# Reordering the first 60 microseconds: parameter loads on SyncE's queue behind the first weight tiles, norm vectors spread by TensorE, chunks 0 and 1 interleaved by token tile

## The edit

Gain and offset of the first norm are no longer broadcast to 128 partitions by transfers of 512 KB each. They arrive as four rows of 512, TensorE multiplies each by a column of ones into one bank of `psA`, and ScalarE copies the banks to `lnin_g` and `lnin_b`. The parameter transfers go from ScalarE's queue to SyncE's, behind weight tile 3; x tiles 2 and 3 go behind weight tile 0. The first square root's table is loaded by an activation that doesn't wait for data. On TensorE the units of 24 matmuls of chunks 0 and 1 alternate by token tile, and the hooks 1 to 8 move two half chunks later.

```diff
@@ sync
-        for t in range(TT):
+        def load_x(t):
             sp.dma_start(xt[:, t, :], x_tiles[t]).then_inc(x_in[t], 16)
+        def load_params():
...
+            sp.dma_start(bias_raw[:, 512:768], a["b_down"][0].rearrange("e (q c) -> (e q) c", c=256)).then_inc(bias_in, 16)
+        load_x(0)
+        load_x(1)
...
+            if c == 0:
+                load_x(2)
+                load_x(3)
+            if c == RAW - 1:
+                load_params()
@@ gpsimd
+        g.memset(ones[:], 1.0).then_inc(ones_ready, 1)
@@ scalar
-        act.dma_start(lnin_g[:], bcast(a["ln_in_g"])).then_inc(lnin_in, 16)
-        act.dma_start(lnin_b[:], bcast(a["ln_in_b"])).then_inc(lnin_in, 16)
+        act.dma_start(ln_rows[0:33:32, :], a["ln_in_g"].rearrange("(n c) -> n c", c=512)).then_inc(lnin_in, 16)
+        act.dma_start(ln_rows[64:97:32, :], a["ln_in_b"].rearrange("(n c) -> n c", c=512)).then_inc(lnin_in, 16)
...
         act.wait_ge(eps_ready, 1)
+        s_.activation(warm, eps_c, ACT.Sqrt)
+        act.wait_ge(lnin_spread, 1)
+        s_.copy(lnin_g[:], psA[:, 0:2, :].rearrange("p b c -> p (b c)")).then_inc(lnin_ready, 1)
+        s_.copy(lnin_b[:], psA[:, 2:4, :].rearrange("p b c -> p (b c)")).then_inc(lnin_ready, 1)
         std(0)
-        act.dma_start(sm_raw[:, :, 0:RANK], w_in[:, :, C_LOW:C_LOW + RANK]).then_inc(small_in, 16)
...
-        act.dma_start(bias_raw[:, 512:768], a["b_down"][0].rearrange("e (q c) -> (e q) c", c=256)).then_inc(bias_in, 16)
-        for t in range(TT):
-            if t + 1 < TT:
-                std(t + 1)
-            h_hi(t)
-            if t == 0:
-                dense_hi(0)
+        std(1)
+        dense_hi(0)
+        h_hi(0)
+        std(2)
         dense_hi(1)
+        h_hi(1)
+        std(3)
+        h_hi(2)
+        h_hi(3)
@@ vector
-        for t in range(TT + 1):
...
-        h_lo(TT - 1)
+        x_stats(0)
+        x_stats(1)
+        dve.wait_ge(lnin_ready, 2)
+        x_apply(0)
+        dense_lo(0)
+        x_stats(2)
+        h_lo(0)
+        x_apply(1)
         dense_lo(1)
+        x_stats(3)
+        h_lo(1)
+        x_apply(2)
+        h_lo(2)
+        x_apply(3)
+        h_lo(3)
@@ tensor
+        pe.wait_ge(ones_ready, 1)
+        pe.wait_ge(lnin_in, 32)
+        for b in range(4):
+            row = slice(32 * b, 32 * b + 1)
+            ins = mm(psA[:, b, :], ones[row, :], ln_rows[row, :], start=True, stop=True)
+        ins.then_inc(lnin_spread, 1)
         pe.wait_ge(const_ready, build.const_total)
...
         turn_h(0)
...
-        for c in range(NCD):
+        first_unit(0, 0)
+        turn_h(1)
+        first_unit(1, 0)
+        first_unit(0, 1)
+        turn_h(2)
+        first_unit(1, 1)
+        first_unit(0, 2)
+        turn_h(3)
+        first_unit(1, 2)
+        first_unit(0, 3)
+        first_unit(1, 3)
+        for s in range(4):
+            hook(s)
+        for c in range(2, NCD):
             for half in range(2):
                 chunk_half(c, half)
                 hook(2 * c + half)
```

More of the change, by code:

```diff
@@ L152, in build @@
     w_up = at("w_up", 174, [33, T])
+    ln_rows = at("ln_rows", 160, [97, 512])
     state = at("state", 176, [P, NCH, GDV])
@@ L251, in build @@
     eps_c = vec(1)
+    warm = vec(1)
     ovbase = vec(1)
@@ L273, in build @@
     lnin_in, small_in, params_in, bias_in = S("lnin_in"), S("small_in"), S("params_in"), S("bias_in")
+    ones_ready, lnin_spread, lnin_ready = S("ones_ready"), S("lnin_spread"), S("lnin_ready")
     lnmix_in, lnffn_in = S("lnmix_in"), S("lnffn_in")
@@ L340, in wo_high, with half_order, chunk_halves @@
         return (whi if j % 2 == 0 else wlo)[:, (NCD - SPL + j // 2) % SPL, :]
+    def half_order(c, half):
+        return 2 * half + c if c < 2 else 2 * c + half
+    def chunk_halves(c):
+        return 3 if c == 0 else 2 * (c + 1)
     def evac_sem(c):
@@ L384, in _ @@
     def _(sp):
-        for t in range(TT):
+        def load_x(t):
             sp.dma_start(xt[:, t, :], x_tiles[t]).then_inc(x_in[t], 16)
+        def load_params():
+            w_in = a["w_in"][0].rearrange("(k p) c -> p k c", p=P)
+            sp.dma_start(sm_raw[:, :, 0:RANK], w_in[:, :, C_LOW:C_LOW + RANK]).then_inc(small_in, 16)
+            sp.dma_start(sm_raw[:, :, RANK:RANK + FH], w_in[:, :, C_FF:C_FF + FH]).then_inc(small_in, 16)
+            sp.wait_ge(w_up_zero, 1)
+            sp.dma_start(w_up[0:RANK, :], a["w_gla_gate_up"][0]).then_inc(params_in, 16)
+            sp.dma_start(w_up[32:33, :], a["b_gla_gate"]).then_inc(params_in, 16)
+            sp.dma_start(b_f, bcast(a["b_forget"][0], FH)).then_inc(params_in, 16)
+            with nc.allow_non_contiguous_dma(reason="256 gains onto partitions"):
+                sp.dma_start(g_norm, a["g_gla_norm"][0].rearrange("(c p) -> p c", p=P)).then_inc(params_in, 16)
+            sp.dma_start(w_rt[:], a["w_router"][0].rearrange("(k p) e -> p k e", p=P)).then_inc(params_in, 16)
+            sp.dma_start(b_rt[:], bcast(a["b_router"][0], E)).then_inc(params_in, 16)
+            sp.dma_start(bias_raw[:, 0:512], a["b_gate_up"][0].rearrange("e (q c) -> (e q) c", c=512)).then_inc(bias_in, 16)
+            sp.dma_start(bias_raw[:, 512:768], a["b_down"][0].rearrange("e (q c) -> (e q) c", c=256)).then_inc(bias_in, 16)
+        load_x(0)
+        load_x(1)
         sources = {n: a[n][0] for n in ("w_in", "w_gla_proj", "w_fox_proj", "w_out")}
@@ L458, in _ @@
         marks = Steps(pool, const_ready, 0)
-        for t, v in ((ident, 0.0), (ident_b, 0.0), (suffix, 1.0), (incl, 1.0), (strict, 1.0), (ones, 1.0),
+        for t, v in ((ident, 0.0), (ident_b, 0.0), (suffix, 1.0), (incl, 1.0), (strict, 1.0),
                      (ones_dv, 1.0 / GDV), (negmask, 0.0), (smT, 1.0)):
@@ L593, in dense_hi @@
             if c >= SPL:
-                act.wait_ge(half_done, 2 * (c - SPL + 1))
+                act.wait_ge(half_done, chunk_halves(c - SPL))
             s_.copy(whi[:, c % SPL, :], raw[:, c % RAW, :]).then_inc(hi_ready, 1)
@@ L608, in _ @@
         act.wait_ge(eps_ready, 1)
+        s_.activation(warm, eps_c, ACT.Sqrt)
+        act.wait_ge(lnin_spread, 1)
+        s_.copy(lnin_g[:], psA[:, 0:2, :].rearrange("p b c -> p (b c)")).then_inc(lnin_ready, 1)
+        s_.copy(lnin_b[:], psA[:, 2:4, :].rearrange("p b c -> p (b c)")).then_inc(lnin_ready, 1)
         std(0)
-        w_in = a["w_in"][0].rearrange("(k p) c -> p k c", p=P)
-        act.dma_start(sm_raw[:, :, 0:RANK], w_in[:, :, C_LOW:C_LOW + RANK]).then_inc(small_in, 16)
[L612 to L621, removed]
-        act.dma_start(bias_raw[:, 512:768], a["b_down"][0].rearrange("e (q c) -> (e q) c", c=256)).then_inc(bias_in, 16)
-        for t in range(TT):
-            if t + 1 < TT:
-                std(t + 1)
-            h_hi(t)
-            if t == 0:
-                dense_hi(0)
+        std(1)
+        dense_hi(0)
+        h_hi(0)
+        std(2)
         dense_hi(1)
+        h_hi(1)
+        std(3)
+        h_hi(2)
+        h_hi(3)
         act.wait_ge(small_in, 32)
@@ L637, in evacuate @@
             kind, j = DENSE[c][:2]
-            act.wait_ge(half_done, 2 * c + half + 1)
+            act.wait_ge(half_done, half_order(c, half) + 1)
             bank = 2 * (c % 2) + half
@@ L673, in hook @@
         def hook(s):
-            if s == 1:
+            if s == 3:
                 act.wait_ge(small_done, 1)
                 s_.copy(smT[0:RANK + FH, :], psX[0:RANK + FH, 2, :]).then_inc(smT_evac, 1)
-            if s == 2:
+            if s == 4:
                 act.wait_ge(fl_done, 1)
                 s_.copy(fl[:], psX[:, 3, 0:TT * FH].rearrange("p (t c) -> p t c", t=TT)).then_inc(fl_evac, 1)
-            if s == 3:
+            if s == 5:
                 act.wait_ge(gate_pre, 1)
                 log_sigmoid_tail(la[:], psX[:]).then_inc(la_ln, 1)
-            if s in (5, 6):
+            if s in (7, 8):
                 for b in range(2):
-                    t = 2 * (s - 5) + b
+                    t = 2 * (s - 7) + b
                     act.wait_ge(suf_done, t + 1)
@@ L689, in hook @@
                     s_.activation(gtmp[:, b, :], psX[:, t, :], ACT.Exp, scale=1.0 / TAU).then_inc(kd_exp, 1)
-            if s == 7:
+            if s == 9:
                 act.wait_ge(tot_done, 1)
@@ L693, in hook @@
                               scale=1.0 / TAU).then_inc(dec_ready, 1)
-            if s == 8:
+            if s == 10:
                 act.wait_ge(lsf_in, 1)
@@ L870, in h_lo, with x_stats, x_apply @@
             v.tensor_tensor(hT_lo[:, :, cols], ps, hT_hi[:, :, cols].bitcast(F32), ALU.subtract).then_inc(hT_lo_s, 1)
-        for t in range(TT + 1):
[L873 to L883, removed]
-        h_lo(TT - 1)
-        dense_lo(1)
+        def x_stats(t):
+            dve.wait_ge(x_in[t], 16)
+            norm_stats(t, xt[:, t, :], seq)
+        def x_apply(t):
+            norm_apply(t, t, xt[:, t, :], lnin_g[:], lnin_b[:], seq).then_inc(h_norm, 1)
+        x_stats(0)
[6 more added lines that the diff above has]
+        x_apply(1)
```

(29 more changed lines are left out.)

## The program it belongs to

```python
def reference(x, ln_in_g, ln_in_b, w_in, ...):
    h = layer_norm(x, ln_in_g, ln_in_b)
    proj = h @ w_in[l]                       # (512,1024) @ (1024, IN_COLS)
    (gq, gk, gv, g_low, g_r, fq, fk, fv, f_f, z_gla, z_fox) = split_cols(proj, IN_SPLITS)
    log_a = log_sigmoid(g_low @ w_gate_up + b_gate) / GLA_TAU     # inside gla_branch
    ...                                      # gated linear attention, forgetting attention, merge
    ...                                      # top-4-of-32 mixture of experts, last norm
```

## Baseline

| what | value |
|---|---|
| time, median of 3 | 1929.81 us (1926.93 to 1930.73) |
| profiled execution, its own time | 1928.25 us |
| its span in the profile | 1926.6 us |
| TensorE busy | 1830.2 us, 95% |
| VectorE busy | 1387.5 us, 72% |
| ScalarE busy | 1081.2 us, 56% |
| share of TensorE in the chain that ended last | 91% |
| ScalarE's cast of a 128x2048 weight tile (line 595), mean | 1.908 us |
| TensorE busy in 0 to 10, 10 to 20, 20 to 30, 30 to 40 us | 0.00, 1.94, 2.90, 10.00 us |

### Its profile

One profiled execution on the slowest core, in us unless ns is written; L12 is line 12 of the kernel. 1 busy time (PEld: TensorE's weight loads), 2 busy tenths in 40 slices (PEclk: granted clock), 3 DMA queues, 4 the chain that ended last, 5 costly groups with the idle time before them and its releaser, 6 DMA issues.

```text
span 1926.6 us, 25983 instructions
## 1 busy us (share of the span) xinstructions
PE 1830.2 (95%) x9168; PEld 1505.0 (78%) x9169; DVE 1387.5 (72%) x1373; ACT 1081.2 (56%) x857; POOL 274.9 (14%) x253
## 2 busy tenths in 40 slices
PE   4999999999999868999999999999999999999984
PEld 4997897778888856888888888888888888888862
DVE  6224523332434467999999999999999999999965
ACT  2423323454412145777777777777777777777750
POOL 2000000000000011212212212212212212212200
PEclk9999999999999878999999999999999999999997
DMA  8322122212231367999999999999999999999945
GB/s 263 96 88 66 56 76 66 66 44 88 88 108 68 136 244 268 342 366 370 353 368 370 351 368 369 350 374 368 353 375 366 356 373 373 344 378 366 351 160 223
DMA packets 139842, 490.59 MB, mean 255 GB/s; under 512 B 20097, under 2 KB 65537, under 8 KB 106514
## 3 DMA queue, kind: packets, MB, share of 16 engines
q1 hardware_dynamic: 119168, 461.40, 64.4%
q0 software_dynamic: 16336, 26.78, 3.9%
q10 hardware_dynamic: 4290, 1.73, 0.4%
HBM read 483.29 MB, written 23.86 MB: 263 GB/s over the span
## 4 chain that ended last, share of the span: by engine, by line
PE 91%; DVE 5%; DMA 1%; issue 1%; ACT 1%; ACTq 0%; DVEq 0%; POOLq 0%
PE psA L1240 21%; PE psA L1242 20%; PE psA L1241 20%; PE psX L1240 6%; PE psX L1241 6%; PE psX L1242 6%; PE psX L1247 4%; DVE wlo L1028 1%; PE psX L1393 1%; PE psX L1379 1%; PE psX L1352 1%; PE psX L1510 1%; PE psA L1445 1%; PE psA L1491 1%; PE psX L1462 1%
## 5 line engine op out<-in xcount | busy, mean ns | idle before, releaser
L1028 DVE TENSOR_TENSOR wlo<-raw,whi 128x2048 fp32r<-128x2048 f32 x384 | 859.7, 2284 | 36.8 <-ACT whi L772 36.7
L772 ACT CAST whi<-raw 128x2048 fp32r<-128x2048 f32 x384 | 727.6, 1911 | 231.7 <-PE psA L1242 218.3
L1240 PE MATMUL psA<-whi,xT_hi 128*128 128x512 f32 x1024 | 407.0, 397 | 2.4 <-issue 2.4
L1242 PE MATMUL psA<-whi,xT_lo 128*128 128x512 f32 x1024 | 400.4, 391 | 0.0
L1241 PE MATMUL psA<-wlo,xT_hi 128*128 128x512 f32 x1024 | 400.3, 391 | 0.0
L1240 PEld LDWEIGHTS psA<-whi,xT_hi 128*128 128x128 f32 x1024 | 193.5, 189 | 41.3 <-issue 2.8
L1242 PEld LDWEIGHTS psA<-whi,xT_lo 128*128 128x128 f32 x1024 | 193.0, 189 | 41.6
L1241 PEld LDWEIGHTS psA<-wlo,xT_hi 128*128 128x128 f32 x1024 | 193.6, 189 | 38.4
L1240 PE MATMUL psX<-whi,aT_hi 128*128 128x512 f32 x512 | 202.7, 396 | 5.8 <-DVE aT_lo L1121 5.8
L1242 PE MATMUL psX<-whi,aT_lo 128*128 128x512 f32 x512 | 200.0, 391 | 0.0
L1241 PE MATMUL psX<-wlo,aT_hi 128*128 128x512 f32 x512 | 200.0, 391 | 0.0
(11 more groups left out here) (288 smaller groups left out, 2394.2 us busy)
## 6 DMA issues: line engine op xcount, KB each, us to landing
raw<-in_w_gate_up SPq DMA_DIRECT2D x256, 1024.0 KB, 7.3
raw<-in_w_down SPq DMA_DIRECT2D x128, 1024.0 KB, 7.1
raw<-in_w_in SPq DMA_DIRECT2D x32, 1024.0 KB, 5.5
yrows<-y_dram SPq DMA_DIRECT2D x4, 2048.0 KB, 14.6
raw<-in_w_gla_proj SPq DMA_DIRECT2D x4, 1024.0 KB, 5.1
raw<-in_w_fox_proj SPq DMA_DIRECT2D x4, 1024.0 KB, 5.1
raw<-in_w_out SPq DMA_DIRECT2D x4, 1024.0 KB, 5.1
xt<-in_x SPq DMA_DIRECT2D x4, 512.0 KB, 8.3
```

The source lines that it names most:

```text
L772: s_.copy(xsplit(c)[0], xraw(slot)).then_inc(hi_ready, 1)
L1028: v.tensor_tensor(lo, xraw(slot), hi.bitcast(F32), ALU.subtract).then_inc(lo_ready, 1)
L1240: mm(dst, sh, mh, start=first, stop=False)
L1242: return mm(dst, sl, mh, start=False, stop=last)
```

## On the chip

Change in run time: -0.48%.

The changed kernel takes 1921.19 us (median, 1920.34 to 1921.99) against 1930.27 us for the kernel before in the same comparison: 9.1 us less, a ratio of 0.9952, 95% interval 0.9942 to 0.9962. Measured once more on another occasion, beside other kernels, it took 1922.73 us against 1928.44 us, a ratio of 0.9965 (0.9954 to 0.9977). It is faster, by some 6 to 9 us, under half a per cent.

A forecast was written before the change was run, and what follows sets the result against it. TensorE was taken as the bound from its first product on; starting 7.5 to 8 us earlier, less one gap of about 1 us, gave 7 us less. Predicted 1922.8 us, 1919.5 to 1927 us 8 times in 10.

The forecast's parts named there:

- The main cause: First norm: ScalarE issues the parameter transfers before its second square root at 20.53 us; removing that wait starts TensorE earlier.
- That the end moves by what the start moves: From TensorE's first product at 28.69 us on: the end moves by that start's shift, less new gaps; 7 us less.
- The start: TensorE's first product, at 28.69 us before, was to come 7.5 to 8 us earlier.
- The norm's rows: Loads of the first norm's gain and offset: the rows were to land at 3 to 4 us.
- The spread: Four float32 products of 512 columns on just-started TensorE: about 7 us, ending near 10.5 us.
- ScalarE's copies and VectorE's steps up to the low half of tile 0: Behind the spread: copies and square roots to 13 us, first apply to 15.8, low half of tile 0 near 21 us.
- a wait of 1 us for chunk 1's split: Behind TensorE's first unit: VectorE's apply (2.7 us) and chunk 1's split (2.3 us) leave one gap of about 1 us.
- the forecast of 7 us net: Whole kernel: 7 us less, all carried to the end, since TensorE holds 91% of the chain.
- The fear that interleaving was needed to cover VectorE's work: Experiments' theory 2: chunk 0 alone can't cover VectorE's 5 us a tile; gaps of 3 us and more behind the start.
- The strongest way to the other side: Late rows, chunk 1's split waiting, parameters delaying the small product: new gaps of 9 us, 1932 us; slower by over 0.2%: 0.05.

The follow-up runs named there:

- the four separating kernels: Four kernels separating the parameter transfers' place, the spread and the interleaving, against the kernel before at 1928.97 us: ratios 0.9970, 0.9980, 0.9978 and 1.0011.

## Review

### Why the prediction was right in direction and range, and what it had wrong

The prediction was 1922.8 us, in a range of 1919.5 to 1927.0 us, faster with a chance of 0.76. Measured: 1921.19 us, a ratio of 0.9952 (0.9942 to 0.9962), and 0.9965 in a second comparison.

**The main cause** is where the prediction put it. ScalarE issued ten small parameter transfers between its first and second square root of the first norm, from 8.1 to 20.5 us, and the casts, the low splits and TensorE's first product stood behind them. With these transfers moved to SyncE and nothing else changed, the first product started 6.18 us earlier (22.51 instead of 28.69 us) and the kernel took 1922.07 us against 1928.97 us, a ratio of 0.9970. With everything else of the change kept and only these transfers put back on ScalarE, the first product was at 28.69 us again and the kernel took 1930.89 us, a ratio of 1.0011. The Trainium skill says, in "DMA: Bandwidth & Descriptors", section "Issuing engines are not separate DMA queues", that starting transfers from several engines saves only the sequencer's time for starting them, "which is usually small relative to the DMA itself". Here that time was not small: 4.55 us for the issue of the router's bias of 16 KB alone, in a computing engine's stream.

**That the end moves by what the start moves** was right for this part: with the parameters moved alone, the start came 6.18 us earlier and the attention's first score 6.19 us earlier (314.75 instead of 320.94 us). The 6.9 us between the medians fits. It was right because TensorE had no gap behind its first product, before or after, and because the same work stood behind it. For the whole change the second condition failed, as told below.

**The start was mis-sized**, which is the step that failed first: 7.5 to 8 us was forecast, 9.69 us measured (19.00 instead of 28.69 us). Two terms were far off and partly cancel. The norm's rows were to land at 3 to 4 us, for which the prediction gave no row; they landed at 6.9 us, the transfers of 4 KB taking up to 4.7 us beside the x tiles. The spread was to take 7 us, twice the 3.63 us of the gate's four products; it took 2.1 us, because its four products overlapped. So the vectors were spread at 9.1 us instead of 10.5, which is 1.4 of the 2 us by which the start was underrated. The rest is small: ScalarE's copies and VectorE's steps up to the low half of tile 0 took 9.8 us instead of 10.5, and the low half ended at 18.9 us, not 21.

**"So the end moves by what that start moves, less any new gap"** was the second step that failed, for the change as a whole. No gap came: TensorE was busy 10.00 of 10.00 us behind the start, also where a wait of 1 us for chunk 1's split had been forecast. But 2.3 of the 9.69 us went without a gap. The first unit of 24 matmuls ran at the pace of 1.2 GHz throughout and took 5.19 us instead of 3.80, a loss of 1.39 us. And the eight transposes of token tile 1, which TensorE had done ahead of its first product in the kernel before, now stand behind it: 0.87 us. That leaves 7.43 us, and the attention's first score product came 7.40 us earlier. Behind it another 0.9 us was lost, most of it at the start of the experts' part, with a longer gather of the tokens (4.51 instead of 4.02 us) and a slightly lower granted clock (0.81 against 0.82 over 170 us); the share of each is open. The span is 6.5 us shorter. So the forecast of 7 us net came out near the measured 6 to 9 us partly by luck: a start underrated by 2 us met losses of 2.3 us where 1 us was allowed, for another reason.

**What the parts are worth.** By the first product's start: parameters 6.18 us, interleaving 3.30 us more (19.21 us with parameters on SyncE and interleaving but broadcast vectors; the early table load, the order of the x tiles and the order of VectorE's and ScalarE's work are in this step), spread 0.21 us more. In time, the spread is worth nothing measurable: side by side the changed kernel had 0.9965 and the same with broadcast vectors 0.9963. The fear that interleaving was needed to cover VectorE's work was unfounded: without it TensorE was busy 18.00 of 18.00 us behind its first product. The interleaving's own worth is small. The changed kernel starts 3.51 us earlier than the kernel with only the parameters moved, and 1.39 and 0.87 us of that are lost again, which leaves 1.25 us, an estimate from the traces. A gain in time is not shown: the intervals with interleaving (0.9942 to 0.9987 over four comparisons) and without it (0.9958 to 0.9983 with only the parameters moved) overlap. With the parameters back on ScalarE, where the start gains nothing, the kernel with spread and interleaving was slower than the kernel before, 1930.89 against 1928.97 us.

**The strongest way to the other side**, late rows and parameters that hold up the small product, came half true: rows were late by 3 us, but the small parameters, issued from 11.9 to 25.6 us, were used only at 39 us.

### What to carry to other kernels

Look for transfer issues in the stream of an engine that computes: the profile doesn't count them as busy, but a chain that goes through the engine's queue ("ACTq", then "issue") shows them, and moving them to an engine with nothing else to do costs no work. Before adding machinery to save bytes, ask what the next wait is: here the lighter load of the norm vectors made x tile 1 land about 3 us sooner, but the first apply then waited for the spread and began 0.8 us later than with broadcast vectors (11.57 against 10.81 us). Predict a start from the chain of the engine that feeds it, allow for the slower pace of TensorE's first microseconds, and compare what work stands behind the start in the two kernels: here 0.87 us of transposes had moved behind it.

### What the runs showed of the hardware

- Four float32 products of 512 columns, each with one row of its own group of 32 partitions, ran as eight matmuls of 1.05 to 1.22 us in 2.09 us together; one after another they would add up to 9 us. The gate's four products of the same width, over 33 partitions each, took 3.63 us. So the four overlapped. The Trainium skill's "TensorE: Matmul & The Clock Gate", section "The mechanism" of Part 3, says that matmuls on different row groups run concurrently in the array; this trace agrees.
- The issue of a transfer can take microseconds: 3.57 us for 32 KB and 4.55 us for a broadcast of 16 KB on ScalarE's queue, 4.06 us for 32 KB on SyncE's, against 0.36 to 0.70 us for the others in ScalarE's list. It isn't the size or the shape alone: the same broadcast of 16 KB took 0.72 us on SyncE's queue. What sets it is not shown.
- Transfers that stand behind compute instructions in ScalarE's program can be issued while these still run: with the parameters back on ScalarE, behind two copies and a square root, their issuing began at 9.32 us, and the square root ran until 11.4 us.
- TensorE's pace after a wait: the transposes at 14.32 us were followed by 2.7 us idle, and the matmuls from 19.00 us ran at the pace of 1.2 GHz for 5 us. In the kernel before the transposes at 27.10 us ran straight into the products, and the pace rose inside the first unit, at about 30.6 us. The granted clock in the profile's rows is 1.00 in both stretches, so here only the distance of the matmuls (0.21 or 0.12 us for 256 columns) shows the level. The Trainium skill's "TensorE: Matmul & The Clock Gate", section "What's actually happening", has the default state as the throttled one, which activity releases; the pace in both traces agrees.
- The granted clock also fell while TensorE counted as busy: to 0.50 in 70 to 75 us of the changed kernel and to 0.69 in 65 to 70 us of the kernel before, in both behind the gate products of 33 partitions. Two executions of the same kernel differ by one such stretch in the gated attention, 1.6 us.
- The scatter between runs goes with the mean granted clock of the run. Of the kernel before, beside which the four separating kernels ran, eight runs had 0.975 and took 1926.5 to 1926.9 us, and thirteen had 0.973 and took 1928.5 to 1930.2 us. Of the changed kernel's second set, three had 0.973 and took 1920.0 to 1921.1 us, and two had 0.970 and took 1925.5 and 1925.8 us.
